# Expert picks taken from low ranks to high ones, and a gate copy placed behind the fourth group of picks

## The edit

`picks_of(g)` gives the four picks of group g, and `column(n)` the column of pick n in the list of expert rows. Before, a group held ranks r, r+4, r+8 and r+12 of one head, and the heads came one after the other. After it, a group holds four neighbouring ranks of one head: ranks 12 to 15 and then 8 to 11 of heads 0 and 1, the same of heads 2 and 3, then ranks 4 to 7 and at last 0 to 3 of all four heads (rank 0 is the best). GpSimd waits for the experts of the group's own head. ScalarE's two copies of the second gate's sums stand behind group 3 instead of ahead of group 0.

```diff
--- before.py
+++ after.py
@@ -72,13 +72,18 @@
 PICK_GROUPS = PICKS // PER
 
 
+
+PICK_ORDER = [(head + pair, first) for pair in (0, 2) for first in (12, 8) for head in (0, 1)]
+PICK_ORDER += [(head, first) for first in (4, 0) for head in range(4)]
+
+
 def picks_of(g):
-
-    return slice(g // 4 * TOPK + g % 4, (g // 4 + 1) * TOPK, 4)
+    head, first = PICK_ORDER[g]
+    return slice(head * TOPK + first, head * TOPK + first + PER)
 
 
 def column(n):
-    return n // TOPK * TOPK + n // PER % 4 + n % PER * 4
+    return picks_of(n // PER).start + n % PER
 
 
 LEAD = 3
@@ -319,8 +324,8 @@
                 for kind, n in GATHERS:
                     if kind == "down":
                         s = n % DOWN_RING
-                        if n % (PICKS // 2) == 0:
-                            pool.wait_ge(experts_ready, n // (PICKS // 2) + 1)
+                        if n % PER == 0:
+                            pool.wait_ge(experts_ready, PICK_ORDER[n // PER][0] // 2 + 1)
                         if n >= DOWN_RING:
                             pool.wait_ge(dots_done, n - DOWN_RING + 1)
                         elif n >= HOMES:
@@ -751,9 +756,6 @@
                 top_weights(0)
                 query_scores(1)
                 top_weights(1)
-                for g in range(2):
-                    act.wait_ge(tile_used, END[f"gate2_{g}"])
-                    act.activation(gate[:, g, :], bank[2 + g][:, :], ACT.Copy).then_inc(gate2_ready, 1)
                 for k in range(PICK_GROUPS):
                     act.wait_ge(dots_done, PER * (k + 1))
                     act.activation(gelus[:, PER * k:PER * (k + 1)], dots[:, PER * k:PER * (k + 1)],
@@ -764,6 +766,11 @@
                     for n in range(PER):
                         act.activation(diag[k % DIAGS][:, n, :], v("token"), ACT.Identity,
                                        scale=acts[:, PER * k + n:PER * k + n + 1]).then_inc(diag_ready, 1)
+
+                    if k == DIAGS:
+                        for g in range(2):
+                            act.wait_ge(tile_used, END[f"gate2_{g}"])
+                            act.activation(gate[:, g, :], bank[2 + g][:, :], ACT.Copy).then_inc(gate2_ready, 1)
 
             @block.vector
             def _(dve):
```

## The program it belongs to

```python
def peer_ffn(h, w_query, sub_keys, expert_down, expert_up):
    q = (hf @ w_query).reshape(n_tok, PEER_HEADS, 2, PEER_HALF)
    s = jnp.einsum('nhpd,hpkd->nhpk', q, sub_keys).astype(jnp.float32)
    sv, si = lax.top_k(s, PEER_TOPK)
    cand = (sv[:, :, 0, :, None] + sv[:, :, 1, None, :]).reshape(n_tok, PEER_HEADS, PEER_TOPK * PEER_TOPK)
    cidx = (si[:, :, 0, :, None] * N_KEYS + si[:, :, 1, None, :]).reshape(n_tok, PEER_HEADS, PEER_TOPK * PEER_TOPK)
    top, pos = lax.top_k(cand, PEER_TOPK)
    idx = jnp.take_along_axis(cidx, pos, axis=-1)
    gate = jax.nn.softmax(top, axis=-1)
    u = expert_down[ib]  # ib, gb: idx, gate
    a = jnp.einsum('td,thkd->thk', hb, u).astype(jnp.float32)
    act = (jax.nn.gelu(a, approximate=False) * gb).astype(hb.dtype)
    vv = expert_up[ib]
    return jnp.einsum('thk,thkd->td', act, vv)

def reference(...):
    mod = silu(c) @ w_ada + b_ada
    shift1, scale1, gate1, shift2, scale2, gate2 = jnp.split(mod, N_MOD, axis=-1)
    ...  # sub-layer 1: attention and pooling
    h2 = modulate(rms_norm(x, norm2_g[l]), shift2, scale2)
    x = x + gate2[:, None, :] * peer_ffn(h2, w_query[l], sub_keys[l], expert_down[l], expert_up[l])
```

## Where the time went without the edit

| | |
|---|---|
| time, median of 3 runs | 867.64 us (866.81 to 870.8) |
| profiled execution, time | 867.38 us |
| its span, slowest core (core 7) | 865.6 us |
| spans of the 8 cores | 849.9 to 865.6 us |
| PE (matmul) busy | 572.0 us, 66% |
| DVE busy | 218.6 us, 25% |
| POOL busy | 127.1 us, 15% |
| ACT busy | 62.2 us, 7% |
| chain that ended last | DMA 76%, PE 13%, issue 4%, DVE 2%, POOL 2% |
| moved | 276.52 MB, mean 319 GB/s |

### One profiled run, no edit

One profiled execution on the slowest core, in us unless ns is written; L12 is line 12 of the kernel. 1 busy time (PEld: TensorE's weight loads), 2 busy tenths in 40 slices (PEclk: granted clock), 3 DMA queues, 4 the chain that ended last, 5 costly groups with the idle time before them and its releaser, 6 DMA issues.

```text
span 865.6 us, 5893 instructions; the slowest of 8 cores (849.9 to 865.6 us)
## 1 busy us (share of the span) xinstructions
PE 572.0 (66%) x2352; PEld 182.1 (21%) x2352; DVE 218.6 (25%) x393; ACT 62.2 (7%) x155; POOL 127.1 (15%) x132
## 2 busy tenths in 40 slices
PE   3866686986866666666666666775654663667667
PEld 1211142432311111111111112222111211122222
DVE  1000011030000010000100001068209865568781
ACT  0200020011000000010000001010011100101110
POOL 0000000000000000000000000012007656356631
PEclk9999999999999999999899999997686697699999
DMA  8999999999999999999999999999948999889962
GB/s 275 339 345 345 330 338 344 346 337 332 345 345 331 345 340 344 335 343 339 340 345 340 339 340 342 339 342 335 335 175 244 337 332 334 292 278 316 336 247 88
DMA packets 47419, 276.52 MB, mean 319 GB/s; under 512 B 13298, under 2 KB 13554, under 8 KB 13818
## 3 DMA queue, kind: packets, MB, share of 16 engines
q1 hardware_dynamic: 28960, 207.64, 70.4%
q0 software_dynamic: 18432, 68.51, 23.7%
HBM read 341.32 MB, written 0.52 MB: 395 GB/s over the span
## 4 chain that ended last, share of the span: by engine, by line
DMA 76%; PE 13%; issue 4%; DVE 2%; POOL 2%; another core or an unknown queue 1%; SPq 1%; ACT 0%; POOLq 0%; DVEq 0%
DMA slot<-stream 64%; DMA slot<-up,up_rows 10%; PE bank L363 5%; PE bank L624 5%; PE bank L438 3%; DMA home_keys<-down,expert 3%; DVE products_b L999 1%; SPq L298 1%; POOL slot L346 1%; POOL slot L334 0%; PE h_rows L460 0%; DVE x L1010 0%; DVE gate L1009 0%; ACT L759 0%
## 5 line engine op out<-in xcount | busy, mean ns | idle before, releaser
L363 PE MATMUL bank<-slot,cond_rep 128*64 128x512 f32 x768 | 203.4, 656 | 121.2 <-DMA slot<-stream 120.8
L624 PE MATMUL bank<-slot,diag 128*64 128x512 f32 x512 | 133.9, 684 | 80.8 <-DMA slot<-up,up_rows 72.2
L363 PE MATMUL bank<-slot,h_t 128*64 128x512 f32 x448 | 106.5, 602 | 46.3 <-DMA slot<-stream 44.9
L363 PEld LDWEIGHTS bank<-slot,cond_rep 128*64 128x64 f32 x768 | 50.7, 145 | 266.6 <-DMA slot<-stream 184.3
L334 POOL DMA_INDIRECT home_xr<-down,expert x6 | 6.1, 1013 | 579.9 <-DVE expert L973 578.6
L624 PEld LDWEIGHTS bank<-slot,diag 128*64 128x64 f32 x512 | 45.2, 157 | 169.5 <-issue 157.9
L346 POOL DMA_INDIRECT slot<-up,up_rows x64 | 63.3, 989 | 108.6 <-DVE up_rows L991 47.9
L363 PEld LDWEIGHTS bank<-slot,h_t 128*64 128x64 f32 x448 | 28.7, 136 | 119.3 <-DMA slot<-stream 65.7
L795 DVE TENSOR_TENSOR small<-h_rows,vec 128x8 f32<-128x8 f32 x8 | 1.0, 166 | 173.2 <-PE h_rows L382 173.2
L363 PE MATMUL bank<-slot,m_t 128*64 128x512 f32 x128 | 31.0, 605 | 17.9 <-DMA slot<-stream 17.1
L999 DVE CUSTOM_DVE_ANT_0 products_a<-slot,h_rows 128x2048 f32<-128x2048 f32 x11 | 25.1, 2284 | 17.0 <-DMA slot<-down,expert 14.8
(11 more groups left out here) (174 smaller groups left out, 331.7 us busy)
## 6 DMA issues: line engine op xcount, KB each, us to landing
slot<-stream SPq DMA_DIRECT2D x194, 1024.0 KB, 33.5
xr<-x_rows SPq DMA_DIRECT2D x1, 1024.0 KB, 13.9
pool_wt<-pool_w SPq DMA_DIRECT2D x1, 1024.0 KB, 32.1
keys<-keys_t SPq DMA_DIRECT2D x1, 1024.0 KB, 33.6
slot<-up,up_rows POOLq DMA_INDIRECT x64
vec<-vec_in SPq DMA_DIRECT2D x1, 488.5 KB, 5.0
slot<-down,expert POOLq DMA_INDIRECT x22
out<-x SPq DMA_DIRECT2D x1, 256.0 KB, 2.1
```

The source lines that it names most:

```text
L363: mm = pe.matmul(bank[b][h * T:(h + 1) * T, :], lhs(cc), w[:, c, h, :], start=(cc == 0 and not opened), stop=(cc == 2 * count - 1))
L624: mm = pe.matmul(bank[g][h * T:(h + 1) * T, :], diag[n // PER % DIAGS][:, n % PER, :], rows[:, h * BANK:(h + 1) * BANK], start=(n == 0), s ...
```

## Measured

| | before | after |
|---|---|---|
| median of 10 runs each | 868.36 us (866.42 to 873.09) | 861.36 us (856.32 to 864.96) |
| profiled execution: time, span | 867.38, 865.6 us | 863.02, 861.2 us |
| median span of the 8 cores in it | 859.4 us | 848.2 us |

The account below looks back on a forecast made before the run. The prediction took the kernel as bound by transfers almost everywhere, except from 636 to 656 us; 867.6 less 14 for idle transfer, plus 8 for light groups, less 3 for late groups gave 859; it predicted 858 us, 80% range 847 to 868.

Parts of the forecast that it names:

- The first gelu no longer waits behind ScalarE's gate copy, worth 14 us of idle transfer time: From 636 to 656 us DMA engines are 0.32 busy; removing ScalarE's 37.05 us wait for gate2 wins 13 plus 1 us.
- The argument from transfers: All bytes must still be moved, so the gain is the idle transfer time, 14 us, not 37 us.
- The first weighting: It moves from 648 us to about 612, queuing dots, downs and first ups while the weight stream still runs.
- The low ranks are light, the high ones heavy, and a light group cannot go faster than 10 us: Low ranks' rows are skipped most; eight gathers on GpSimd take 10 us a group, four dots 2.28 us each.
- Light groups leave 8 us of transfer time idle: Four or so light groups fall behind the stream's end, with 2 us of idle transfer in each, 8 us in all.
- Late groups win back 3 us: Late, heavy groups are purely transfer-bound and win back about 3 us of the gaps the middle shows.
- The order costs 5 us net: The new pick order adds 8 us idle in light groups and wins back 3 us in late ones.
- The tail behind the last dot stays about 20 us: At the kernel's end, the time behind the last dot was claimed to stay about 20 us.
- The way to slower: light groups that give back 24 us: Nearly empty low ranks leave 6 us or more idle in four or more light groups: 875 us; chance of slower 0.11.

## Looking back

### Why the prediction was right in its outcome, and which term was off

The forecast was 858 us, as 867.6 - 14 + 8 - 3 = 859 us by the sum, and 861.36 us was measured beside 868.36 before. Moving ScalarE's gate copies gave about 15 us, and the new order took about 7 of them back. The time came out near the forecast in part by luck: on the slowest core the order cost 14.7 us of idle transfer time where 8 were forecast, and won back some 7 us where 3 were forecast, and the two misses in part cancel. By parts:

- *The first gelu no longer waits behind ScalarE's gate copy, worth 14 us of idle transfer time.* Right, and it is the whole gain and the main cause of the result. Before, that copy waited 37.05 us for TensorE. With the copies moved and the old order kept the kernel took 854.12 us beside 869.07, 15.0 us less. The argument from transfers, that not 37 us but only their idle time can be won, held: on core 7 the DMA share from 636 to 656 us went from 0.32 to 0.94 in that kernel, and the idle transfer time from 636 to 700 us, as the mean of the eight cores, from 15.9 to 4.4 us. The first weighting was forecast for 612 us and came at 615 with the full change.
- *The low ranks are light, the high ones heavy, and a light group cannot go faster than 10 us.* Right. From 655 to 700 us 32% of the gathers' packets carry a row on core 7, from 700 to 820 us 57%, and from 667 to 697 us the gelus of the light groups come every 9.9 us. VectorE's dots alone do not set that pace: with dots of half length (and 2 MB more of up rows on core 7) the kernel took 861.46 us beside 867.57, and core 7 still had 16.3 us of idle transfer time from 636 to 700 us. In that stretch GpSimd issues its gathers at 1.26 us each, eight to a group, with two longer waits (3.90 and 4.31 us), and TensorE is busy for 19.18 of 20 us from 656 to 676 us. Which of the two holds the light groups there stays open. The Trainium skill, page "DMA: Bandwidth & Descriptors", section "SWDGE vs HWDGE vs iDMA", says that software on GpSimd computes the descriptors of the DMAs that GpSimd issues. The trace fits this: a gather keeps GpSimd for 0.99 us even where about two rows in three are skipped.
- *Light groups leave 8 us of transfer time idle.* This is the term of the sum that was mis-sized for the slowest core, as 2 us in each of four groups. On core 7 the transfers are idle for 6.8 + 5.0 + 5.0 = 16.8 us from 636 to 700 us, near 3 us in each of some six groups that are taken in that time; with the copies moved alone the same core has 1.2 + 0.2 + 0.7 = 2.1 us there. So the order adds 14.7 us of idle time on that core. As the mean of the eight cores it adds 11.5 - 4.4 = 7.1 us, which is near the forecast.
- *Late groups win back 3 us.* Right in kind, and too small for the slowest core: from 700 to 780 us core 7 is idle for 0 us after the change, for 6.4 us before, and for 7.2 us with only the copies moved. The means of the eight cores are 0.3, 3.4 and 4.0 us, so that the forecast fits the mean core here too.
- *The order costs 5 us net.* In the old place of the copies it did: the order alone made 869.07 into 873.95 us (ratio 1.0051, interval 1.0031 to 1.0071), 4.9 us. Beside the moved copies it cost more. It turns a ratio of 0.9827 into 0.9911, which is 0.8% of the time before, or some 7 us; taking the outer ends of both intervals, 0.4% to 1.3%. With the same groups in a sequence that alternates light and heavy the kernel took 852.73 us beside 867.57 (0.9829), so the cost lies in the sequence and not in the grouping. With heavy groups first it took 860.06 us beside 869.07, and the idle time stood at the end, where the light groups then are.
- *The tail behind the last dot stays about 20 us.* Too low by 4 us before the change, and it grew. From the last gelu to the end of the span core 7 takes 24.3 us before (841.3 to 865.6) and 27.0 us after (834.2 to 861.2). No run shows why it grew by 2.7 us.
- *The way to slower: light groups that give back 24 us.* It did not come for the full change, where a light group leaves near 3 us idle on core 7 and not 6, but the order did give back about half of what the copies won.

One more thing decides the measured time: it is that of the slowest core. In the profiled execution the median span of the eight cores fell by 11.2 us (859.4 to 848.2), the slowest core's by 4.4 us. It is no accident of one execution: over the 12 executions on record after the change the median core takes 848.9 us (median of the executions) and core 7 is the slowest in 10, while with the copies moved alone the median core takes 846.7 us. So the order costs the median core about 2 us and the slowest about 7.

After the change core 7's light stretch is the emptiest of all: 10.7 MB of gathers from 655 to 700 us, where core 1 moves 14.1 MB. Its bytes in all do not explain it: core 7 moves 68.5 MB of gathers and ends at 861.2 us, core 3 moves 68.9 MB and ends at 847.6. Core 7's experts were also chosen 4.5 us later in the profiled execution after (583.1 against 578.6 us), which belongs to the stream ahead of the change and hides part of its gain in that pair of traces. The forecast took core 7's rows for all cores and said nothing of this spread; that the emptier light stretch makes core 7 the last is read from these numbers and was not tested by itself.

### What to carry to other kernels

An in-order engine that does a copy early "because it is needed some time" can starve a whole pipeline; put such work behind the point where its input is there anyway, and price the gain by the idle time of the resource that bounds the kernel, not by the length of the wait. Where items differ in bytes but cost the same to issue and to compute, do not sort them: the light ones run at the pace of the engines (here 10 us and more for a group of four picks) with the transfers partly idle, the heavy ones at the transfer rate. A change with two parts wants each part run alone before it is kept whole: here one part was worth 15 us and the other took back 7, and the part alone (854.12 us) was the better kernel.

### What was not expected of the hardware

- A gather takes GpSimd the same 0.99 us and 0.27 us of gap on core 7 whether most of its rows are skipped or few. A skipped row still leaves a packet: the 128 gathers leave 18432, 144 each, on every core, while the bytes differ (65.3 to 68.9 MB). In the light stretch 2751 of 4055 packets are under 512 B.
- Halving each of the 64 dots from 2.28 to 1.22 us left the idle transfer time of the light stretch where it was (16.3 us against 16.8 on core 7, 12.1 against 11.5 as the mean of the eight). It also changed the bytes, since a gelu of zero decides whether an up row is fetched: 70.48 MB against 68.51 on that core.
- Turned round, heavy groups first, the same groups gave 0.9891, no worse than light first: the stream's last tiles and heavy gathers share the transfers at 339 to 341 GB/s without a hole.
